# The second expert stage's entry: first rows by a slot table, residual on GpSimd, another order on VectorE

### What is the reference?

```python
def block(x, c, l, mixer, ...):
    sh1, sc1, g1, sh2, sc2, g2 = split(silu(c) @ w_mod[l] + b_mod[l], 6)
    y, st = mixer(x * (1 + sc1) + sh1)
    x = layer_norm(ALPHA * x + g1 * y, ln1_g[l], ln1_b[l])
    f = grouped_moe(x * (1 + sc2) + sh2, w_router, b_router, w_gate[l], w_up[l], w_down[l])
    x = layer_norm(ALPHA * x + g2 * f, ln2_g[l], ln2_b[l])

def grouped_moe(h, ...):
    probs = softmax(h @ w_router + b_router)
    # the group with the largest sum of its two best; in it the two best experts
    gates = two best probs / their sum
    for e in range(16):
        a = silu(h @ w_gate[e]) * (h @ w_up[e])
        y = y + gates[..., e] * (a @ w_down[e])
```

### What was edited?

For the second block only (`l == 1`):

- VectorE compares each token's rank (1 to 128) with a row of 1 to 128, for experts 0 and 1, into 0/1 matrices `FIRST`; ten small bf16 products with token numbers give a table `tab_i`: for each slot of the first two items, the token in it. GpSimd writes `HN` to `hn_d` in DRAM beforehand and gathers the first pair's rows from there by the table, straight into `HG`. The scatters follow, by tile, in two groups.
- `restore` becomes ten `tensor_tensor` on GpSimd behind the scatters.
- The low part of unit 0 stands ahead of `route`; the gates (`weigh`) stand behind the low part of unit 2; the waits for the tables are later on ScalarE and TensorE, and the broadcasts for the last norm (`gate_norm`) are issued before the last pair.
- The fifth `HN` tile moves to `BC`. Constants for the table are loaded at the start, and some semaphores are merged (at the start, `c_in` with `cst_in`).

```diff
+        hn_d = dram("hn_d", (TOK, D))
-        HN = [view((2 * SPLIT - 2) * UW + t * D, D) for t in range(TILES)]
+        HN = [view((2 * SPLIT - 2) * UW + t * D, D) for t in range(NT)] + [BC[:, 0, :]]
+        FIRST = over("FIRST", [P, 2, TILES, P], BF16, SC_AT, 0)
+        HALF = 2 * 2
...
+        def pair_count(eng, l):
+            return eng.value_load(np_i[0:1, l:l + 1], min_val=NE // 2 - 1, max_val=ITEMS // 2 - 1)
...
@@ sync queue @@
-                sp.wait_ge(S("scattered"), 16 * 2 * TILES * (l + 1))
-                for j in range(2):
-                    sp.dma_start(HG[j], h_items[:, j, :]).then_inc(S(f"rows_in{j}"), 16)
+                if l == 0:
...
+                else:
+                    sp.wait_ge(S("first_in"), 32)
+                    for j in range(2):
+                        sp.nop().then_inc(S(f"rows_in{j}"), 16)
...
@@ TensorE @@
-                pe.wait_ge(S("tables"), l + 1)
-                first, last = pairs(pe, l)
+                if l:
+                    pe.wait_ge(S("rank_step"), 5)
+                    for j in range(2):
+                        for t in range(TILES):
+                            last = pe.matmul(bank[4][:, 2 * j:2 * j + 2], FIRST[:, j, t, :], bf_tok[:, t, :],
+                                             start=t == 0, stop=t == TILES - 1)
+                    last.then_inc(S("rank_step"), 1)
+                first = pairs_before(pe, l)
-                turn_rows(0, first)
+                if l:
+                    pe.wait_ge(S("dest_rdy"), 2)
+                    turn_rows(0, first)
+                pe.wait_ge(S("tables"), l + 1)
+                last = pair_count(pe, l)
...
@@ ScalarE @@
+                first = pairs_before(act, l)
+                if l:
+                    high(first, 0)
                 act.wait_ge(S("lg_step"), 2 * l + 1)
                 act.activation(PR, LG, ACT.Exp).then_inc(S("lg_step"), 1)
-                for u in range(SPLIT):
+                for u in range(l, SPLIT):
                     high(first, u)
-                act.wait_ge(S("tables"), l + 1)
-                act.wait_ge(S("x_rdy"), TILES * m)
-                if l:
-                    gate_norm(m)
                 take_rows(0, first)
+                act.wait_ge(S("tables"), l + 1)
+                last = pair_count(act, l)
                 with act.Fori(0, last) as k:
                     pair(first + k, False)
+                if l:
+                    act.wait_ge(S("x_rdy"), TILES * m)
+                    gate_norm(m)
                 pair(first + last, True)
...
@@ GpSimd @@
+                    for t in range(TILES):
+                        pool.wait_ge(S("hn"), TILES * m + t + 1)
+                        pool.dma_start(hn_d[cols(t), :], HN[t][0:rows(t), :]).then_inc(S("h_st"), 16)
+                    pool.wait_ge(S("h_st"), 16 * (len(LATE) + TILES))
+                    pool.wait_ge(S("rank_step"), 7)
+                    for j in range(2):
+                        pool.indirect_dma_start(out=HG[j], out_offset=None, in_=hn_d,
+                                                in_offset=bass.IndirectOffsetOnAxis(ap=tab_i[:, j:j + 1], axis=0))\
+                            .then_inc(S("first_in"), 16)
+                    pool.wait_ge(S("dest_rdy"), 2)
+                    for t in range(TILES):
+                        for k in range(2):
+                            scatter(t, k, "scattered" if t < HALF // 2 else "scattered_rest")
+                    for t in range(TILES):
+                        x = X[0:rows(t), t, :]
+                        nc.gpsimd.tensor_tensor(x, x, BC[0:rows(t), 1, :], ALU.mult)
+                    pool.drain()
+                    for t in range(TILES):
+                        x = X[0:rows(t), t, :]
+                        nc.gpsimd.tensor_tensor(x, x, BC[0:rows(t), 2, :], ALU.add).then_inc(S("x_rdy"), 1)
...
@@ VectorE, in route @@
+                if l:
+                    STT(flat(VAL), bank[1][:, 0:TILES * NE], 1.0, flat(mb[:, :, :]), ALU.add, ALU.mult)
+                    D_()
+                    for j in range(2):
+                        last = TT(FIRST[:, j, :, :], VAL[:, :, j:j + 1].to_broadcast([P, TILES, P]),
+                                  bf_row[:, :].rearrange("p (o r) -> p o r", o=1).to_broadcast([P, TILES, P]), ALU.is_equal)
+                    last.then_inc(S("rank_step"), 1)
...
+                if l:
+                    dve.wait_ge(S("rank_step"), 6)
+                    dve.tensor_reduce(tabf, bank[4][:, 0:4].rearrange("p (j c) -> p j c", c=2), AX.X, ALU.add)
+                    D_()
+                    dve.tensor_copy(tab_i[:, :], tabf).then_inc(S("rank_step"), 1)
...
@@ VectorE, in experts @@
-                restore(m - 1)
                 if l == 0:
+                    restore(0)
...
+                else:
+                    low_unit(first, 0)
+                    route(l)
+                    low_unit(first, 1)
+                    take_rows(0, first)
+                    dve.wait_ge(S("scattered"), 16 * (2 * TILES + HALF))
+                    low_unit(first, 2)
+                    weigh()
+                    dve.wait_ge(S("scattered_rest"), 16 * (2 * TILES - HALF))
+                    low_unit(first, 3)
+                last = pair_count(dve, l)
```

More of the change, by code:

```diff
@@ L69 @@
 CST_W = _at
+FIND_W = P + 2 * TILES
 def constants():
     f = np.float32
-    cst = np.zeros((P, CST_W), f)
+    cst = np.zeros((P, CST_W + FIND_W), f)
     def put(name, a):
@@ L136, in constants @@
     put("gneps", np.full((P, 1), GN_EPS, f))
+    cst[:, CST_W:CST_W + P] = i[None, :] + 1
+    cst[:, CST_W + P::2] = i[:, None]
+    cst[:, CST_W + P + 1::2] = (np.arange(TILES) * P)[None, :]
     inv = np.power(f(10000.0), -np.linspace(0.0, 1.0, RDK // 2, dtype=f)).astype(f)
@@ L197, in trunk @@
         bf_cum = sb("bf_cum", [P, 2, P], BF16)
+        bf_row = sb("bf_row", [P, P], BF16)
+        bf_tok = sb("bf_tok", [P, TILES, 2], BF16)
+        tab_i = sb("tab_i", [P, 2], I32)
         wr = sb("wr", [P, KD, NE])
@@ L386, in trunk @@
         XT = view(15 * D, KD, TOK)
+        FIND = view(20 * D, FIND_W)
         MT = BC[:, 1, 0:2 * KD * (DEC + 1)].rearrange("p (k r) -> p k r", r=DEC + 1)
@@ L523, in rview @@
             return view(ro[0] - int(np.prod(shape)), *shape)
-        LG, PR, KEY, EQ, S1, S2, PM, DST = [rview(TILES, NE) for _ in range(8)]
+        LG, PR, KEY, EQ, S1, S2, PM, DST, VAL = [rview(TILES, NE) for _ in range(9)]
         PAIRS = rview(TILES * NG, 6)
@@ L531, in trunk @@
         itf = rview(ITEMS - NE + 2)
+        tabf = rview(2)
         mb = over("mb", [P, TILES, NE], BF16, ATT_AT, 0)
@@ L548, in pairs_before @@
             return first
+        def pair_count(eng, l):
+            return eng.value_load(np_i[0:1, l:l + 1], min_val=NE // 2 - 1, max_val=ITEMS // 2 - 1)
         def pairs(eng, l):
-            return pairs_before(eng, l), eng.value_load(np_i[0:1, l:l + 1], min_val=NE // 2 - 1, max_val=ITEMS // 2 - 1)
+            return pairs_before(eng, l), pair_count(eng, l)
         def raw(s):
@@ L632, in moe_loads @@
                     load_unit(l, slice(UNITS[u][0], UNITS[u][0] + 1), UNITS[u], u)
-                sp.wait_ge(S("scattered"), 16 * 2 * TILES * (l + 1))
-                for j in range(2):
-                    sp.dma_start(HG[j], h_items[:, j, :]).then_inc(S(f"rows_in{j}"), 16)
+                if l == 0:
+                    sp.wait_ge(S("scattered"), 16 * 2 * TILES)
+                    for j in range(2):
+                        sp.dma_start(HG[j], h_items[:, j, :]).then_inc(S(f"rows_in{j}"), 16)
+                else:
+                    sp.wait_ge(S("first_in"), 32)
+                    for j in range(2):
+                        sp.nop().then_inc(S(f"rows_in{j}"), 16)
                 sp.wait_ge(S("tables"), l + 1)
@@ L640, in rows_of @@
                 def rows_of(j, k):
+                    if l:
+                        sp.wait_ge(S("scattered"), 16 * (2 * TILES + HALF))
+                        sp.wait_ge(S("scattered_rest"), 16 * (2 * TILES - HALF))
                     sp.wait_ge(S(f"hg_ps{j}"), (first + k) * 2 + 4)
@@ L904, in _ @@
                 pe.nop().then_inc(S(f"hg_ps{j}"), 2)
-            pe.wait_ge(S("cst_in"), 16)
+            pe.wait_ge(S("cst_in"), 64)
             pe.wait_ge(S("c_step"), 1)
@@ L1383, in turn_decode @@
             def turn_decode():
-                pe.wait_ge(S("s_p"), 1)
+                pe.wait_ge(S("s_nb"), 2)
                 for q in range(NPG):
@@ L1570, in next_block @@
                 split(*unit_after(blk))
-            act.dma_start(CROW[0:DEC, :], A["c_sample"]).then_inc(S("c_in"), 16)
-            act.dma_start(CROW[DEC:DEC + 1, :], A["c_prompt"]).then_inc(S("c_in"), 16)
-            act.dma_start(cst[:, :], A["cst"]).then_inc(S("cst_in"), 16)
+            act.dma_start(CROW[0:DEC, :], A["c_sample"]).then_inc(S("cst_in"), 16)
+            act.dma_start(CROW[DEC:DEC + 1, :], A["c_prompt"]).then_inc(S("cst_in"), 16)
```

(92 more changed lines are left out.)

### What does the profiler show before the change?

The page is one execution under the profiler, slowest core; times in us unless marked ns, Lnnn a source line. Parts: engine busy times, 40 slices in busy tenths (PEclk is TensorE's granted clock), DMA queues, the critical chain, the costliest instruction groups (busy, mean ns, idle before and its releaser), DMA issues.

```text
span 1925.3 us, 22576 instructions
## 1 busy us (share of the span) xinstructions
PE 1616.9 (84%) x7597; PEld 1138.6 (59%) x7597; DVE 1244.7 (65%) x1837; ACT 873.0 (45%) x1032; POOL 100.9 (5%) x149
## 2 busy tenths in 40 slices
PE   5899999899989984999998469989789639999980
PEld 2555456664667543878776056655456538787760
DVE  2442663426544547988986653378867679888868
ACT  1232433234331234888774322332462428788741
POOL 0001100001000002000000200000000020000011
PEclk8999999999999976999999558999799669999995
DMA  8667852228333669999998621212503379999963
GB/s 312 258 226 283 314 204 98 66 88 297 118 110 103 225 210 355 367 391 394 392 391 306 245 89 47 66 45 52 164 28 101 109 264 384 391 394 392 391 228 122
DMA packets 199839, 434.11 MB, mean 225 GB/s; under 512 B 15904, under 2 KB 20016, under 8 KB 198725
## 3 DMA queue, kind: packets, MB, share of 16 engines
q1 hardware_dynamic: 174338, 339.04, 49.3%
q0 software_dynamic: 18384, 73.10, 9.9%
q10 hardware_dynamic: 7036, 20.93, 3.1%
HBM read 378.84 MB, written 66.78 MB: 231 GB/s over the span
## 4 chain that ended last, share of the span: by engine, by line
PE 56%; DMA 14%; DVE 14%; ACT 5%; DVEq 5%; issue 5%; POOL 1%; ACTq 0%; SPq 0%; POOLq 0%
PE bank L713 23%; PE bank L1183 15%; DMA RING<-in_w_gate 4%; PE bank L697 4%; DMA RING<-in_w_up 3%; ACT WH L1781 2%; DVE WL L2678 2%; PE bank L735 2%; PE bank L764 2%; DMA RING<-in_w_mod 1%; PE bank L1108 1%; DMA RING<-in_w_in_ret 1%; PE bank L704 1%; DVE RINGR L2180 1%; PE bank L1104 1%
## 5 line engine op out<-in xcount | busy, mean ns | idle before, releaser
L2678 DVE TENSOR_TENSOR WL<-RING,WH 128x2048 fp32r<-128x2048 f32 x192 | 435.9, 2289 | 64.6 <-ACT WH L1781 63.5
L713 PE MATMUL bank<-RINGR,HTH 128*128 128x512 f32 (+3 forms) x1264 | 411.6, 409 | 9.1 <-DVE RINGR L2180 9.1
L1781 ACT ACTIVATE WH<-RING 128x2048 fp32r<-128x2048 f32 x192 | 364.9, 1916 | 119.5 <-PE bank L1183 98.0
L713 PEld LDWEIGHTS bank<-RINGR,HTH 128*128 128x128 f32 (+1 forms) x1264 | 232.4, 193 | 101.4 <-issue 35.2
L713 PE MATMUL bank<-RINGR,HTL 128*128 128x512 f32 (+3 forms) x632 | 253.8, 402 | 0.0
L2180 DVE TENSOR_TENSOR RINGR<-RING,RINGR 128x2048 fp32r<-128x2048 f32 (+1 forms) x48 | 106.1, 2211 | 191.7 <-PE bank L735 139.2
L697 PE MATMUL bank<-cst,M 128*128 128x128 f32 (+2 forms) x699 | 111.9, 290 | 136.3 <-DMA M<-h_d 54.0
L1183 PE MATMUL bank<-WH,HGH 128*128 128x512 f32 x512 | 204.7, 400 | 4.6 <-DVE HGL L2687 4.6
L1183 PE MATMUL bank<-WH,HGL 128*128 128x512 f32 x512 | 201.5, 394 | 0.0
L1183 PE MATMUL bank<-WL,HGH 128*128 128x512 f32 x512 | 201.3, 393 | 0.0
L697 PEld LDWEIGHTS bank<-cst,M 128*128 128x128 f32 (+2 forms) x699 | 88.9, 155 | 183.6 <-DMA M<-h_d 55.0
(11 more groups left out here) (339 smaller groups left out, 2172.6 us busy)
## 6 DMA issues: line engine op xcount, KB each, us to landing
RING<-in_w_gate SPq DMA_DIRECT2D x64, 1024.0 KB, 11.4
RING<-in_w_up SPq DMA_DIRECT2D x64, 1024.0 KB, 11.9
RING<-in_w_down SPq DMA_DIRECT2D x64, 1024.0 KB, 11.6
RING<-in_w_mod SPq DMA_DIRECT2D x48, 1024.0 KB, 10.8
RING<-in_w_in_ret SPq DMA_DIRECT2D x24, 1024.0 KB, 5.3
RING<-in_state_ret SPq DMA_DIRECT2D x16, 1024.0 KB, 7.3
out_ret_sample<-RING POOLq DMA_DIRECT2D x16, 1024.0 KB, 6.7
h_d<-y_d POOLq DMA_DIRECT2D x8, 1536.0 KB, 8.0
```

The costliest lines, as they stand in the source:

```text
L713: last = pe.matmul(out, x_[:, c, :], w_[:, c, :], start=start and c == n == 0, stop=stop and c == 3 and n == 2)
L1781: act.activation(WH[:, u % SPLIT, :, :], raw(u % RAW), ACT.Copy).then_inc(S("hi_rdy"), 1)
L2678: TT(WL[:, u % SPLIT, :, :], raw(u % RAW), WH[:, u % SPLIT, :, :].bitcast(F32), ALU.subtract)\
```

### What were the times without the change?

| what | value |
|---|---|
| time, median of 3 runs | 1922.77 us (1921.18 to 1926.27) |
| profiled execution's own time | 1927.05 us |
| its span | 1925.3 us |
| TensorE busy | 1616.9 us, 84% |
| VectorE busy | 1244.7 us, 65% |
| ScalarE busy | 873.0 us, 45% |
| GpSimd busy | 100.9 us, 5% |
| DMA | 434.11 MB, mean 225 GB/s |
| chain that ended last | PE 56%, DMA 14%, DVE 14%, ACT 5%, DVEq 5%, issue 5% |

### Faster or slower?

Slower: a run takes 0.77% more time than it did.

The changed kernel takes 1936.05 us (median of 4 runs, 1934.23 to 1939.68), the kernel before 1924.28 us beside it (1921.18 to 1926.27). The ratio is 1.0077 with a 95% interval of 1.006 to 1.0093: slower, by 11.8 us by the medians, where 1914 us was forecast. The ratio is estimated from all runs and need not equal the quotient of the two medians. The profiled execution took 1934.23 us; its span is 1932.5 us.

What follows compares the result with a forecast made beforehand. The second expert stage was taken as held by its weight transfers, so the stream's start counts: 16 us earlier loads, less 11 for scatters, plus 4 for broadcasts, gives 9; 1922.8 - 9 = 1914 us, range 1907 to 1921.

Steps and rivals of the forecast that it cites:

- the restoring (12.3 us) comes off VectorE: Second expert stage's entry: moving the residual's restoring, ten operations of some 1.26 us, frees VectorE of some 12 us.
- 16 us for earlier loads: Second expert stage's entry: first weight loads, issued at 1569.11 us before, can go at about 1553, when tables are ready.
- 11 for scatters: Loss at the second stage's entry: scatters of 1,040 rows, 4.3 MB, share the loads' time, 11 us at 387 GB/s.
- 4 for broadcasts: Gain at the second stage's entry: the last norm's three broadcasts, 1.6 MB, leave the loads' time, 4 us.
- The strongest way to the other side: GpSimd's passes slow VectorE by half for 30 us, gather late too: 15 us lost, about 1929 us; slower: chance 0.07.
- the gain of 9 us: Net gain forecast at the second expert stage: 16 - 11 + 4, taken as 9 us, giving 1914 us.
- TensorE would start 15 us earlier: Second expert stage: first expert product starts at about 1557 us instead of 1572.46, some 15 us earlier.
- 3 us were taken off for the scatters: Second stage's first pair: low parts of units 2 and 3 wait for scatters ending near 1566, perhaps 3 us lost.
- taking the restoring off the path gains its 12 us: Between second router and second expert stage: restoring stands in the chain to the first product; removing it saves some 12 us.
- the start of the weight stream counts, less the bytes that share its time: Second expert stage: transfers hold it, so the stream's start counts, with scatters added and broadcasts removed from that time.
- the tables were ready at 25.7, as forecast: Second stage's entry: tables ready at about 1553 us, with about 2.5 us of table making added.

### Why was the prediction wrong?

The main cause of the loss is GpSimd's ten passes over the residual, which give it its scale and shift back. They run from 1562.1 to 1573.7 and from 1580.8 to 1600.7 us, beside VectorE's low parts of the first pair's weights, and VectorE and GpSimd hold each other up. Without the passes, all else kept, the kernel took 1921.81 us instead of 1936.05. The reverse also shows it: ten passes on a dead tile, put into the old kernel, raised it from 1922.86 to 1928.45 us.

- **That the restoring (12.3 us) comes off VectorE: this is the step that failed.** It was booked as time gained, and the sum of the forecast (16 us for earlier loads, less 11 for scatters, plus 4 for broadcasts) has no term for what the passes cost VectorE. They cost it more than it had saved, about 20 us: 9.2 us in one product of five elements, and 1.5 to 2.2 us in each of the six low parts beside the passes (3.8 to 4.5 instead of 2.29). Some 8.6 of these 20 us VectorE would have idled for a scatter anyway. The first pair took 54.7 us, and 43.9 without the passes: 10.8 us are theirs. The Trainium skill, page "SBUF — State Buffer", section "SBUF: two separate sides", says that VectorE operations with two SBUF inputs and GpSimd operations that read SBUF lock the same pair of ports, and that the loser blocks for the whole instruction. The trace agrees in kind: low parts and the gates' product have two SBUF inputs and are stretched, while operations with one input in PSUM keep 0.68 us. By that rule alone the small product would have waited for one pass of 2.3 us; it waited for four (9.34 us), and the measurement decides.
- **The strongest way to the other side was this one, and it was given 0.07.** The prediction named GpSimd's passes slowing VectorE by half, with the gather late too, a loss of 15 us at the entry and a time of about 1929 us. The gather was not late. The mechanism was right and so was the size of the loss, 12.8 us (14.2 less 1.4 by which the runs of before differ); what was missing was the gain of 9 us that it was set against.
- **That TensorE would start 15 us earlier was right, and worth little.** From a common mark ahead of the router it started after 31.1 instead of 45.4 us. Only 3 us were taken off for the scatters, for which the low parts of units 2 and 3 wait; with no restoring at all VectorE idled 12.1 us for them, and the kernel took 1921.81 us, level with 1922.86. The last two scatters land 10.1 us after their issue beside the weight loads, and 3.0 us when these are held.
- **That taking the restoring off the path gains its 12 us fell too.** In the kernel before it does stand in the chain to the first product; the scatters and the reading back of the rows do not, as the prediction had it, but run beside it and are done 5 us before that product, when TensorE begins to turn the rows. So the scatters come next once the restoring is gone: with all of the change but the restoring on VectorE the time was 1921.07 us, the same as with no restoring, for its 12.3 us fit into the 12.1 us in which VectorE otherwise waits.
- **That the start of the weight stream counts, less the bytes that share its time, fits the traces; the terms were too large.** The loads came 12.0 us earlier and not 16 (30.1 us from the mark instead of 42.1): the tables were ready at 25.7, as forecast, but the sync queue first waits for the gather, until about 27.6, and then needs 2.4 us more. Without GpSimd's passes the stream is 4.1 us ahead of the old kernel's late in the loop, where the sum had 16 - 11 = 5. Holding the loads for 14.1 us more, until the scatters had landed, delayed that point by 3.1 us, so 11.0 us come back when the scatters run alone, as much as the forecast's term for them; these are single traces. The gain of 4 us for moving the broadcasts was not there: ahead of the last pair they delay its weights (a wait of 15.84 us that the old kernel lacks), and of the 4.1 us about 1.6 are left at the last product; behind the last pair they delay a store (7.66 instead of 2.89 us); back at the entry, with the restoring on VectorE, they left the stream 2.7 us ahead, there and at the last product. In the time none of this is clear of noise: without the passes the kernel is level with the old one.

From the common mark to the end the changed kernel's profiled execution is 10.8 us longer than the old one's: 7.1 by the second pair, 3.7 more by the last product, where the broadcasts run. What the broadcasts cost in the end, within 2 us, stays open.

### What carries over to other kernels?

Before work goes from VectorE to GpSimd, look at what VectorE does meanwhile: here its operations that read two operands from SBUF and GpSimd's passes took turns, and a tiny operation waited out a whole row of passes. And where a stage is held by its stream of transfers, ask not when the first product starts, but how many bytes must pass from the entry on: here an earlier load for the most part changed places with a scatter that another engine needed.

### What did the runs show of the hardware that was not expected?

- A VectorE product of 128x5 elements took 9.34 us beside four back-to-back GpSimd multiplications; GpSimd in turn stood for 7.04 us, between its multiplications and its additions, while VectorE's low parts followed each other closely. In the additions they took turns, at 3.8 to 4.5 us for a low part and 4.4 for four of the five additions (the first took 2.4), against 2.29 for a low part otherwise and 2.3 for a multiplication while VectorE was held (11.63 / 5).
- The landing of the last two scatters went from 3.0 to 10.1 us by weight loads of 1 MB beside them.
- The last pair's store of 512 KB took 7.66 us beside three broadcasts of the same size, and 2.89 us without them.
